# Delta-rule recurrence: z in 64x64 quadrants, another order of the block loop, bonus and sums of squares among the levels, Q and M by one stationary

## What was changed

- The full 128x128 matrix `nbd` with zeros in its diagonal quadrants is gone, with the ScalarE copies that filled it. z is formed by two 64x64 products, each between one half of the rows and the other half of the columns.
- In the block loop the products with b of the next block come ahead of the odd state step instead of behind it; the transposes stay behind it.
- The sums of squares (now two products of 512 columns for a pair, before four of 256) run after level 1, the bonus products (8 for a pair) after level 2. Before, both lay in the block loop. VectorE's maxima, and ScalarE's logarithms of them, move with them.
- The transposed inputs and the chunk matrices share one tensor `tg`, so that one 64x64 stationary gives Q and M in one product of 128 moving columns; before they were two products of 64. VectorE adds to them from two banks of 1024 columns.
- GpSimd forms the received key ahead of the scaled key, and the bonus has two buffers.

```diff
-    G_BR, G_N, G_KA, G_KR = range(4)
-    QUARTER = S // 4
-    BONUS = BLK // 2
-    SUMS = 4
+    T_A, T_B, T_K, T_UP, G_BR, G_N, G_KA, G_KR = range(8)
...
-    tk = sb("tk", [P, BLK, 4, P])
-    gm = sb("gm", [P, BLK, 2, 4, C64])
-    nbd = sb("nbd", [P, BLK, 2, P])
+    tg = sb("tg", [P, BLK, 2, 8, C64])
...
-    def sums_pe(pe, q, i):
+    def bon_dve(dve, q):
+        dve.wait_ge(sem["bon_ps"], q + 1)
+        if q >= 2:
+            dve.wait_ge(sem["bv"], q - 1)
+        dve.tensor_copy(bonus[:, q % 2, :], bank(6)[:, 0:STEPS]).then_inc(sem["bon"], 1)
+
+    def sums_pe(pe, q):
         pe.wait_ge(sem["sq"], q + 1)
-        pe.matmul(sum_out(q, i), same[:, :], kk[:, quarter(i)], start=True, stop=True).then_inc(sem["sum"], 1)
-
-    def bon_pe(pe, p, i):
-        if i == 0:
-            pe.wait_ge(sem["rk"], p + 1)
-            pe.wait_ge(sem["bon"], 2 * p + 1)
-        for x in (2 * i, 2 * i + 1):
-            last = pe.matmul(bank(2)[:, 3 * P + 2 * x:3 * P + 2 * x + 2], r_in[:, x * P:(x + 1) * P], rkw[:, :],
-                             start=True, stop=True)
-        if i == BONUS - 1:
-            last.then_inc(sem["bon_ps"], 1)
+        if q:
+            pe.wait_ge(sem["up_sb"], q)
+        for i in range(2):
+            pe.matmul(bank(6 + i), same[:, :], kk[:, halves(i)], start=True, stop=True).then_inc(sem["sum"], 1)
+
+    def bon_pe(pe, q):
+        pe.wait_ge(sem["rk"], q + 1)
+        pe.wait_ge(sem["bon"], 2 * q + 1)
+        pe.wait_ge(sem["max"], 2 * q + 2)
+        for x in range(BLK):
+            last = pe.matmul(bank(6)[:, 2 * x:2 * x + 2], r_in[:, x * P:(x + 1) * P], rkw[:, :], start=True, stop=True)
+        last.then_inc(sem["bon_ps"], 1)
 
...
         if x:
             pe.wait_ge(sem["g2_sb"], 2 * (BLK * p + x))
-            if x == BONUS:
-                pe.wait_ge(sem["bon"], 2 * p + 2)
         else:
             pe.wait_ge(sem["ar1"], p + 1)
             pe.wait_ge(sem["ar0"], p + 1)
             pe.wait_ge(sem["bt"], p + 1)
             if p:
                 pe.wait_ge(sem["q_sb"], 4 * p)
-            else:
-                pe.wait_ge(sem["max"], SUMS)
-        if x < BONUS:
-            bon_pe(pe, p, x)
         for c in range(2):
...
     def key_pe(pe, p, x):
-        u, g, more = p % 2, planes(KEYS, 2), p + 1 < PAIRS
+        u, g = p % 2, planes(KEYS, 2)
         if x:
             pe.wait_ge(sem["g3_sb"], BLK * p + x)
-            if more and x > BLK - SUMS:
-                pe.wait_ge(sem["max"], SUMS * (p + 1) + x - (BLK - SUMS))
         else:
             pe.wait_ge(sem["kt"], p + 1)
             if p:
                 pe.wait_ge(sem["sx"], 2 * p)
-        if more and x >= BLK - SUMS:
-            sums_pe(pe, p + 1, x - (BLK - SUMS))
...
-                pe.wait_ge(sem["n_sb"], 2 * BLK * (p + 1))
                 pe.wait_ge(sem["g2_sb"], 2 * BLK * (p + 1))
                 if p:
                     pe.wait_ge(sem["y_sb"], p)
             for x in range(BLK):
-                last = pe.matmul(bank(4 + h)[:, at(x)], nbd[:, x, h, :], ul[:, 0, h, x, :], start=True, stop=True)
+                for c in range(2):
+                    last = pe.matmul(bank(4 + h)[hs(1 - c), at(x)], tg[hs(c), x, h, G_N, :], ul[hs(c), 0, h, x, :],
+                                     start=True, stop=True)
             last.then_inc(sem["z_ps"][h], 1)
         for h in range(2):
             pe.wait_ge(sem["z_sb"][h], 5 * p + lv)
             if lv > LV[0]:
                 pe.wait_ge(sem["l_sb"][h], 4 * p + lv - 1)
-            elif h == 0:
-                if p + 1 < PAIRS:
-                    pe.wait_ge(sem["max"], SUMS * (p + 2))
...
+    def both_out(c):
+        return k.ps[(3, 1)[c]][:, :].rearrange("p (x w t) -> p x w t", w=2, t=C64)
...
         for x in range(BLK):
             for h in range(2):
                 for c in range(2):
-                    last = pe.matmul(bank(6 + c)[hs(h), at(x)], wu[hs(c), x, h, 0, :], gm[hs(c), x, h, G_BR, :],
-                                     start=True, stop=True)
+                    last = pe.matmul(both_out(c)[hs(h), x, :, :], wu[hs(c), x, h, 0, :],
+                                     tg[hs(c), x, h, T_B:G_BR + 1:3, :], start=True, stop=True)
         last.then_inc(sem["q_ps"], 1)
         for x in range(BLK):
             for h in range(2):
                 for c in range(2):
-                    last = pe.matmul(bank(2 + c)[hs(h), at(x)], wu[hs(c), x, h, 0, :], tk[hs(c), x, 1, hs(h)],
-                                     start=True, stop=True)
-        last.then_inc(sem["q_ps"], 1)
-        for x in range(BLK):
-            for h in range(2):
-                for c in range(2):
-                    pe.matmul(bank(4 + h)[hs(c), at(x)], gm[hs(c), x, h, G_BR, :], wu[hs(c), x, h, 1, :],
+                    pe.matmul(bank(4 + h)[hs(c), at(x)], tg[hs(c), x, h, G_BR, :], wu[hs(c), x, h, 1, :],
...
-    def spread_act(act, p, x):
-        act.wait_ge(sem["g2_sb"], 2 * (BLK * p + x) + 1)
-        for c in range(2):
-            act.activation(nbd[hs(c), x, :, hs(1 - c)], gm[hs(c), x, :, G_N, :], ACT.Copy).then_inc(sem["n_sb"], 1)
...
-        dve.wait_ge(sem["q_ps"], 3 * p + 1)
-        for s in range(2):
-            dve.tensor_tensor(q_t[:, :, 4 * s:4 * s + 4, :],
-                              two(3)[:, :, 256 * s:256 * s + 256].rearrange("p c (x t) -> p c x t", t=C64),
-                              ar[p % 2][:, 4 * s:4 * s + 4, 1, :].rearrange("p x (c t) -> p c x t", c=2), ALU.add
+        dve.wait_ge(sem["q_ps"], 2 * p + 1)
+        for c in range(2):
+            dve.tensor_tensor(q_t[:, c, :, :], both_out(c)[:, :, 1, :], ar[p % 2][:, :, 1, hs(c)], ALU.add
                               ).then_inc(sem["q_sb"], 1)
-        dve.wait_ge(sem["q_ps"], 3 * p + 2)
-        for s in range(2):
-            dve.tensor_tensor(mt[:, :, 4 * s:4 * s + 4, :],
-                              two(1)[:, :, 256 * s:256 * s + 256].rearrange("p c (x t) -> p c x t", t=C64),
-                              id64[:, :].unsqueeze(1).unsqueeze(1).to_broadcast([P, 2, 4, C64]), ALU.add
-                              ).then_inc(sem["q_sb"], 1)
+            dve.tensor_tensor(mt[:, c, :, :], both_out(c)[:, :, 0, :],
+                              id64[:, :].unsqueeze(1).to_broadcast([P, BLK, C64]), ALU.add).then_inc(sem["q_sb"], 1)
...
                 key_pe(pe, p, x)
+                if x + 1 < BLK:
+                    removed_pe(pe, p, x + 1)
                 if p:
                     chain_pe(pe, p - 1, 2 * x + 1)
                 if x + 1 < BLK:
-                    removed_pe(pe, p, x + 1)
                     transposes_pe(pe, p, x + 1)
             up_pe(pe, p)
             for lv in LV:
                 levels_pe(pe, p, lv)
+                if lv == 1 and p + 1 < PAIRS:
+                    sums_pe(pe, p + 1)
+                if lv == 2 and p + 1 < PAIRS:
+                    bon_pe(pe, p + 1)
             tail_pe(pe, p)
         for e in range(STEPS):
             chain_pe(pe, PAIRS - 1, e)
@@ -2681,8 +2655,6 @@
             more = q < PAIRS
...
             for lv in LV:
                 for s in range(2):
                     levels_dve(dve, p, lv, s)
-                    if p and lv == 2:
+                    if more and lv == 2:
+                        max_dve(dve, q, s)
+                    if p and lv == 3:
                         s2_dve(dve, p - 1, s)
-                    if more and lv == 5:
-                        kk_dve(dve, q, s)
+                if more and lv == 3:
+                    bon_dve(dve, q)
+            if more:
+                for i in range(2):
+                    kk_dve(dve, q, i)
             if p:
                 gate_dve(dve, p - 1)
             given_dve(dve, p)
@@ -2780,16 +2751,16 @@
     def pool_all(pool):
```

More of the change, by code:

```diff
@@ L2022, in rwkv_stage @@
     p_end = [sb(f"p_end{i}", [P, STEPS]) for i in range(2)]
-    bonus = sb("bonus", [P, STEPS])
+    bonus = sb("bonus", [P, 2, STEPS])
     gng = k.w_mu[:, 1, :]
@@ L2067, in rwkv_stage @@
         "ar1", "kt", "rk", "b", "ar0", "bt", "bon_ps", "bon", "bv",
-        "t_ps", "t_sb", "n_sb", "g2_ps", "g2_sb", "g3_ps", "g3_sb", "up_ps", "up_sb", "id_sb", "wu_ps", "wu_sb",
+        "t_ps", "t_sb", "g2_ps", "g2_sb", "g3_ps", "g3_sb", "up_ps", "up_sb", "id_sb", "wu_ps", "wu_sb",
         "s0_ps", "sx", "s_ps", "s_sb", "q_ps", "q_sb", "y_ps", "y_sb",
@@ L2186, in ln_act @@
     def ln_act(act, q, i):
-        act.wait_ge(sem["max"], 4 * q + 2 * i + 2)
+        act.wait_ge(sem["max"], 2 * q + i + 1)
         act.activation(kk[:, halves(i)], kk[:, halves(i)], ACT.Ln).then_inc(sem["rs"], 1)
@@ L2205, in max_dve @@
     def max_dve(dve, q, i):
-        dve.wait_ge(sem["sum"], 4 * q + i + 1)
-        dve.tensor_scalar(kk[:, quarter(i)], sum_out(q, i), 1e-24, None, ALU.max).then_inc(sem["max"], 1)
+        dve.wait_ge(sem["sum"], 2 * q + i + 1)
+        dve.tensor_scalar(kk[:, halves(i)], bank(6 + i), 1e-24, None, ALU.max).then_inc(sem["max"], 1)
     def kk_dve(dve, q, i):
@@ L2252, in receive_pool @@
```

(74 more changed lines are left out.)

14 lines of the change are left out of this document (removed).

## What the kernel has to compute

```python
def rwkv7_mixer(h, ...):                       # layer 1; layer 0 is sparse attention, each followed by a ConvFFN
    ...
    def step(state, inp):                      # 1024 steps, 16 heads, state 64x64 per head, float32
        r_t, w_t, k_t, v_t, kk_t, a_t = inp
        sa = jnp.einsum('bhvk,bhk->bhv', state, -kk_t)
        state = (state * w_t[:, :, None, :]
                 + sa[..., None] * (kk_t * a_t)[:, :, None, :]
                 + v_t[..., None] * k_t[:, :, None, :])
        y = jnp.einsum('bhvk,bhk->bhv', state, r_t)
        return state, y
    ...
    y = (y - mu_y) * lax.rsqrt(var_y + GN_EPS)            # per head
    ...
    y = y + jnp.sum(rh * kh * r_k.astype(f32), axis=-1, keepdims=True) * vh     # the bonus
    y = y.reshape(B, S, D).astype(h.dtype) * g
    return y @ w_o

# before the steps: the sums of squares
kk = (k * k_k).reshape(B, S, H, N).astype(f32)
kk = kk / jnp.maximum(jnp.sqrt(jnp.sum(kk * kk, axis=-1, keepdims=True)), 1e-12)
```

## The kernel as it stood

| | before |
|---|---|
| median of 3 runs | 3406.66 us (3405.82 to 3407.58) |
| profiled execution | 3405.21 us, span 3403.5 us |
| mean granted TensorE clock | 0.952 of full speed |
| TensorE matmul busy | 3071.5 us (90%), 25618 instructions |
| VectorE busy | 1694.8 us (50%) |
| ScalarE busy | 1077.1 us (32%) |
| GpSimd busy | 1457.5 us (43%) |

### One profiled run, no edit

How to read it: one execution, slowest core, us unless ns; L and a number is a source line. 1 busy time by engine, 2 the same in 40 slices (tenths; PEclk the granted TensorE clock), 3 DMA queues, 4 the chain that set the end, 5 groups by cost and what they waited for, 6 DMA issues and landing times.

```text
span 3403.5 us, 62416 instructions
## 1 busy us (share of the span) xinstructions
PE 3071.5 (90%) x25618; PEld 2456.6 (72%) x25618; DVE 1694.8 (50%) x2352; ACT 1077.1 (32%) x1666; POOL 1457.5 (43%) x1457
## 2 busy tenths in 40 slices
PE   5988587898999999998999699999968999999997
PEld 5734365677877887776688588888857878777886
DVE  4488895465454445466022344454443543444345
ACT  2255465513211121125322455455411311211122
POOL 1201000044566656666365335444323565556553
PEclk6899898999999999998999799999978999999998
DMA  6300000341222222221522211111031111111111
GB/s 204 116 1 13 1 1 1 118 155 52 78 88 80 63 77 82 86 62 62 198 94 84 84 40 60 66 55 52 17 102 42 32 56 49 40 41 55 51 40 70
DMA packets 230038, 226.83 MB, mean 67 GB/s; under 512 B 16430, under 2 KB 198273, under 8 KB 229825
## 3 DMA queue, kind: packets, MB, share of 16 engines
q1 hardware_dynamic: 216368, 177.27, 16.9%
q10 hardware_dynamic: 13457, 46.45, 3.7%
HBM read 185.67 MB, written 37.75 MB: 66 GB/s over the span
## 4 chain that ended last, share of the span: by engine, by line
PE 45%; issue 18%; POOL 18%; DVE 9%; DMA 5%; ACT 2%; POOLq 1%; DVEq 0%; SPq 0%; ACTq 0%; PEldq 0%; PEld 0%
POOL w_hi L149 9%; POOL w_lo L151 9%; PE ps L139 7%; PE ps L141 7%; PE ps L140 7%; PE ps L2471 4%; DMA w_raw<-in_f_w_up_dram 2%; DVE d_junk L1368 2%; PE ps L2483 2%; PE ps L1142 2%; DMA w_raw<-in_f_w_down_dram 2%; PE ps L1165 1%; PE ps L1154 1%; PE ps L2377 1%; PE ps L2503 1%
## 5 line engine op out<-in xcount | busy, mean ns | idle before, releaser
L149 POOL TENSOR_TENSOR w_hi<-w_raw,ones 128x128 fp32r<-128x128 f32 (+1 forms) x568 | 469.7, 827 | 1171.6 <-PE ps L141 1005.5
L139 PE MATMUL ps<-hn_hi,w_hi 128*128 128x512 f32 x1408 | 553.4, 393 | 28.9 <-POOL w_lo L151 20.8
L151 POOL TENSOR_TENSOR w_lo<-w_raw,w_hi 128x128 fp32r<-128x128 f32 (+1 forms) x568 | 558.9, 984 | 44.5
L749 DVE SCALAR_TENSOR_TENSOR uc<-u,pc,uc 128x1024 f32<-128x1024 f32 x176 | 272.4, 1549 | 605.1 <-ACT uc L733 592.9
L140 PE MATMUL ps<-hn_lo,w_hi 128*128 128x512 f32 x1408 | 550.7, 391 | 0.0
L141 PE MATMUL ps<-hn_hi,w_lo 128*128 128x512 f32 x1408 | 550.2, 391 | 0.0
L732 ACT ACTIVATE u<-ps 128x1024 f32<-128x1024 f32 x88 | 90.5, 1028 | 942.3 <-PE ps L141 937.7
L139 PEld LDWEIGHTS ps<-hn_hi,w_hi 128*128 128x128 f32 x1408 | 266.0, 189 | 92.8 <-issue 17.7
L141 PEld LDWEIGHTS ps<-hn_hi,w_lo 128*128 128x128 f32 x1408 | 266.0, 189 | 55.8
L140 PEld LDWEIGHTS ps<-hn_lo,w_hi 128*128 128x128 f32 x1408 | 266.1, 189 | 54.6
L139 PE MATMUL ps<-g_hi,w_hi 128*128 128x512 f32 x704 | 279.9, 398 | 10.7 <-POOL w_lo L151 9.7
(11 more groups left out here) (363 smaller groups left out, 5638.0 us busy)
## 6 DMA issues: line engine op xcount, KB each, us to landing
w_raw<-in_f_w_up_dram SPq DMA_DIRECT2D x88, 512.0 KB, 3.9
f_ada_w<-in_ada_w_dram SPq DMA_DIRECT2D x48, 512.0 KB, 3.9
rwkv_scratch<-rp_stage ACTq DMA_DIRECT2D x48, 512.0 KB, 3.0
w_raw<-in_f_w_down_dram SPq DMA_DIRECT2D x176, 128.0 KB, 2.3
rc_raw<-rwkv_scratch SPq DMA_DIRECT2D x32, 512.0 KB, 3.5
d_r<-in_ada_w_dram ACTq DMA_DIRECT2D x24, 512.0 KB, 5.4
ada_w<-in_ada_w_dram SPq DMA_DIRECT2D x16, 512.0 KB, 8.6
xin<-in_x_dram SPq DMA_DIRECT2D x8, 512.0 KB, 7.4
```

Of the source, the lines that this page charges most:

```text
L139: pe.matmul(out, w_hi, x_hi, start=first, stop=False)
L149: pool.tensor_tensor(hi, raw, one, ALU.mult).then_inc(k.w_hi_done, 1)
L151: pool.tensor_tensor(k.w_lo[s][:, tiles, :], raw, hi.bitcast(F32), ALU.subtract).then_inc(k.w_split if n else k.w_half, 1)
L749: dve.scalar_tensor_tensor(out=c[wi][:, :], in0=u[wi][:, tap:tap + S], scalar=k.pc[:, bass.ds(i * (2 * FF_TILES) + col, 1)], in1=c[wi][:, ...
```

## Forecast, written ahead of the run

The prediction took TensorE to bound the recurrence, its eight head pairs running one after the other. It summed 68 + 22 + 3 - 28 = 65 us less, shaded to 60: 3346 us, range 3316 to 3376, chance 0.93 faster.

## Measured

Faster: a run takes 2.2% less time than it did.

| | before | after |
|---|---|---|
| median | 3407.12 us (3405.82 to 3408.59, 4 runs) | 3331.88 us (3324.04 to 3336.83, 4 runs) |
| ratio, 95% interval | | 0.9777 (0.9756 to 0.9798) |
| span of the profiled execution | 3403.5 us | 3322.3 us |

What follows compares the result with a forecast made beforehand.

Steps and rivals of the forecast that it cites:

- z products, forecast 68 us: Levels of the solve: 640 z products at 131 ns instead of 237 ns save 68 us, all on TensorE's path.
- Work moved, forecast as neutral: Sums of squares and bonus products (23.2 and 20.2 us) leave the block loop for the levels; their work stays the same.
- New order, forecast 22 us: Block loop: sums gone and next b products ahead of the odd state step return 0.4 us in each of 56 blocks.
- Charge of 28 us for longer levels: Levels: 0.7 us charged for each of 40, for latency of mask, product and copy, and for sums and their maxima.
- Q and M by one stationary, forecast 3 us: Tail: loads halve but columns do not; issue gaps of 1.34 and 1.19 us may shrink a little, 3 us.
- The way to the other side: Levels held by copies and z issue: z gives nothing, moved work adds 43 us, loop returns 22: 3428 us; slower, chance 0.04.

## Review

### Why the forecast of the time held, and which of its steps did not

The kernel became 75 us faster (3407.12 to 3331.88 us); 60 us were forecast, in a range of 3316 to 3376 us. The sum came out near because misses of both signs met.

- **Main cause.** Two parts carry the 75 us. The z products as two 64x64 products keep TensorE busy for 86.2 us instead of 151.6 us. And the sums of squares and the bonus products left the block loop, which lost 37 us by it (178.8 to 142.0 us, with the order in the loop as before), for levels in which TensorE would otherwise wait for its instructions, where they cost little. With the z products changed alone the kernel took 3385 us, 22 us less than before. With everything but the z products changed it also took 3385 us. Together they give 75 us, 31 us more than the sum of both.
- **How much of that is the two parts helping each other.** Some 20 of the 31 us are the clock (an estimate). With everything but the z products changed, the levels spent 44.2 us at a granted clock of 0.50 and took 273.0 us, where they would have taken about 252.5 us at the pace of the pairs that kept the full clock; with the whole change they spent none there. The kernel with z changed alone lost some of its gain to the clock too (30.7 us at 0.50 against 6.8 us before, between 1940 and 2400 us). What stays for the two parts is some 10 us. The traces show the place: beside full z products the moved work lengthens the levels of a pair at full clock from 28.9 to 32.0 us, 22 us in seven pairs, and beside z in quadrants those of all pairs by 4 us; the tails go the other way, 14 us shorter with full z products. Why the clock fell is not shown.
- **z products, forecast 68 us.** The size was right for the engine's work: busy time fell by 65 us. The step that failed is that this time would come off the path. With z changed alone the levels fell by 23 us only (231.1 to 208.1 us), and 33.2 us of idle time marked as issue appeared in them, of which there was none before. What fails in the sum is thus not a price but a resource that was not in it, the supply of instructions.
- **Work moved, forecast as neutral.** It left the loop, which lost 37 us without the new order, and it cost the levels 4 us (212.0 us with the whole change, 208.1 us with z changed alone). With most of it left out (some 21 us of TensorE time) the levels of all pairs took 211.8 us instead of 212.0 us, the kernel was only 5 to 8 us faster, and the issue gaps of the levels grew from 16.8 to 33.7 us. The forecast had about 33 us too little here.
- **New order, forecast 22 us.** Too large. Undoing it in the kernel after made the block loop 9 us longer and the kernel 5 us slower, which is within the noise, and alone it gave the kernel before 4 us. The forecast rests on a wait of VectorE of 0.85 us in every block, and the trace has it only in the last four blocks of a pair, those that hold the sums; in the last pair, which forms none, it is 0.09 us. So it was the time of the sums ahead of the key products in TensorE's order, not that of the b products, and it went with the sums.
- **Charge of 28 us for longer levels.** The charge was put down to the latency of mask, product and copy, and to the sums. The first did not come: an undisturbed level took 4.1 us, TensorE's own work. Forty of these are 164 us, the moved work lengthens two levels of each of seven pairs by 2.1 us (29 us), and the issue gaps are 16.8 us: 210 us of the measured 212.0 us. The term has the right sign and the wrong content.
- **Q and M by one stationary, forecast 3 us.** It is worth 15 to 18 us. With Q and M apart the tails took 16.6 us more for nearly the same streaming time, half of it in issue gaps (27.1 against 19.1 us), the rest about what 14.8 us of the lower clock in the tails cost that execution. VectorE's adds were put back with them and not tried by themselves.
- **The way to the other side.** The forecast's rival had the z products give nothing, held by ScalarE's copies and by the issue of twice as many z matmuls. The issue was real: it took about half of what z could give when z was changed alone. The copies were not: 2.0 us of waiting. The rival did not turn the sign, as the moved work did not add its 43 us to the levels.

So the total came out near by luck. The z products less the charge were forecast as 40 us and gave 23 us, and the order 13 us less than forecast; the moved work gave 33 us that were forecast as nothing, and Q and M at least 12 us more than forecast. These add up to 15 us more than the 65 us of the sum, near the 79 us by which the recurrence is shorter in the traces.

The evidence for the supply of instructions: the gaps end with "issue", between two of them lie mostly 127 or 128 recorded matmuls, or two or three times as many, instructions arrive in packets of 16 KB that start at least 3.25 us apart, and each gap in the levels ends 2.2 to 3.0 us after such a packet started (20 of 20 in the kernel after, 43 of 43 with z changed alone, 41 of 41 with most of the moved work left out). Two runs go with it: leaving out work with few instructions did not shorten the levels, and splitting Q and M, which adds instructions and no columns, added 15 to 18 us. The trace has no view of the instruction buffer itself.

Why a full product is the dearer one can be read in the traces: its two recorded matmuls are busy for 118 ns each and its weight loads for 114 ns each, while a recorded matmul in quadrants is busy for 34 ns and its load for 31 ns. By the Trainium skill ("TensorE: Matmul & The Clock Gate", LDWEIGHTS) a load's time goes by its columns and not by its rows; its formula gives an estimate of 107 ns for 128 columns, and the 114 ns here are near it. By the Trainium skill ("TensorEngine Tiling (Array Packing)", Key Properties) different tiles can load and multiply in parallel, and the trace agrees: the recorded matmuls of z in the kernel after start in pairs, 6 to 7 ns apart, and the four that do the work of one full product start within about 65 ns; the next four follow after some 120 ns, where the full product takes 237 ns for its two.

### What to carry to other kernels

When large products are cut into small ones, count instructions beside columns and loads: here TensorE got 128 matmuls and their loads every 3.3 us at best, and the stretches denser than that turned a part of their saving into issue gaps. Place work of few instructions and much streaming in such dense stretches, and merge products that share a stationary even where the columns stay the same. A part of a change that looks weak alone may carry the other one, so judge pairs by undoing each from the whole as well as by adding each alone, and compare the granted clocks of the two kernels before calling what is left over an interplay: here it was about two thirds of it.

### What the runs showed of the hardware

- TensorE's instructions came in packets of 16 KB, 256 instructions each, at least 3.25 us apart. Gaps marked as issue ended 2.2 to 3.0 us after the start of a packet in the levels; they lasted up to 1.8 us there and up to 4.3 us in the tails. The kernel before already had such gaps in its tails (26 us).
- Work of TensorE that was left out of a stretch short of instructions (21 us) came back as idle time of 17 us there.
- The recorded matmuls of a full 128x128 float32 product with 64 moving columns start 111 ns apart at a granted clock of 1.00 and 215 ns apart at 0.50.
- The granted clock went to 0.50 for 61.4 us between 1940 and 2400 us with full z products beside the sums and the bonus, 30.7 us with the quadrants alone, 6.8 us before and 3.4 us after, in a stage where TensorE is busy nearly all the time. At half the clock the largest of these is worth some 30 us (an estimate), as much as most effects here; their cause stays open.
